# The low parts of split table rows in attention: the subtraction on GpSimd in place of VectorE

## The edit

The 38 subtractions that make the low parts in attention are issued by GpSimd in a loop of its own, each as soon as its high part is made. VectorE's order in attention keeps everything else. The other stages that split table pieces are not touched.

```diff
     def low(self, dve, i):
         r, b = i % len(self.raw), i % len(self.cut)
         dve.wait_ge(self.high_made, i + 1)
         self.nc.vector.tensor_tensor(self.cut[b][:, 1, :], self.raw[r], self.cut[b][:, 0, :], ALU.subtract).then_inc(self.low_made, 1)
+
+    def low_on_gpsimd(self, pool, i):
+        r, b = i % len(self.raw), i % len(self.cut)
+        pool.wait_ge(self.high_made, i + 1)
+        self.nc.gpsimd.tensor_tensor(self.cut[b][:, 1, :], self.raw[r], self.cut[b][:, 0, :], ALU.subtract).then_inc(self.low_made, 1)
...
                     rows.move(sp, 0, count, count)
                     rows.all_stored(sp, count)
 
+                @block.gpsimd
+                def _(pool):
+                    for i in range(count):
+                        rows.low_on_gpsimd(pool, i)
+
...
                             dve.wait_ge(av_done, m + 1)
                             nc.vector.tensor_copy(MIX[:, g, i * P:i * P + P], O[m % 2]).then_inc(out_copied, 1)
-                        if 2 <= n < STEPS + 2:
-                            for i in range(due(n - 2), due(n - 1)):
-                                rows.low(dve, i)
```

## What the kernel has to compute

```python
def softmax_attend(q, k, v):
    s = jnp.einsum('bqhd,bkhd->bhqk', q, k).astype(jnp.float32) * MLA_SCALE
    p = jax.nn.softmax(s, axis=-1).astype(v.dtype)
    return jnp.einsum('bhqk,bkhd->bqhd', p, v)
...
    out_x = jnp.concatenate([att_x.reshape(...), gla_x], axis=-1) @ w_out
...
def peer_ffn(h, wq, k1, k2, u, v):
    ...
    ue = jnp.take(u, ib, axis=0)
    act = jax.nn.gelu(jnp.einsum('td,thkd->thk', hb, ue), approximate=False)
```

## The kernel as it stood

| what | value |
|---|---|
| median of three runs | 4365.14 us |
| the profiled execution's own time | 4366.11 us |
| its span in the trace | 4364.3 us |
| VectorE busy, whole span | 3194.6 us (73%) |
| GpSimd busy, whole span | 1639.4 us (38%) |
| window 356 to 486 us (attention's steps): TensorE busy | 110.02 us |
| VectorE busy there | 116.53 us |
| ScalarE busy there | 101.27 us |
| GpSimd busy there | 0.00 us |
| DMA share there | 0.83 |

### One profiled run, no edit

How to read it: one execution, slowest core, us unless ns; L and a number is a source line. 1 busy time by engine, 2 the same in 40 slices (tenths; PEclk the granted TensorE clock), 3 DMA queues, 4 the chain that set the end, 5 groups by cost and what they waited for, 6 DMA issues and landing times. The chain is left out here.

```text
span 4364.3 us, 59379 instructions
## 1 busy us (share of the span) xinstructions
PE 3709.9 (85%) x19545; PEld 1930.6 (44%) x19545; DVE 3194.6 (73%) x6186; ACT 1331.1 (30%) x1722; POOL 1639.4 (38%) x1191
## 2 busy tenths in 40 slices
PE   6898779789969595979999978977998888699996
PEld 1555565454525252434444423434555455344442
DVE  2547644539878787679999976853679898588887
ACT  0326521221212021222332215841234343233332
POOL 0400000230323233257777821202334435277774
PEclk8999989899989797989999989988999999799998
DMA  5946654585999898899999972122569888799995
GB/s 207 348 152 236 215 165 149 196 302 190 318 346 326 327 346 308 317 350 403 404 404 404 403 268 74 60 89 73 169 227 330 295 309 300 290 338 345 346 344 219
DMA packets 416426, 1188.55 MB, mean 272 GB/s; under 512 B 40112, under 2 KB 126960, under 8 KB 409584
## 3 DMA queue, kind: packets, MB, share of 16 engines
q1 hardware_dynamic: 241244, 639.88, 40.9%
q0 software_dynamic: 110592, 402.70, 25.6%
q10 hardware_dynamic: 64420, 143.77, 8.6%
HBM read 988.98 MB, written 197.23 MB: 272 GB/s over the span
## 5 line engine op out<-in xcount | busy, mean ns | idle before, releaser
L2094 PE MATMUL ex_R<-ex_vl,hh 128*128 128x512 f16 x1792 | 683.0, 381 | 0.0
L1664 PE MATMUL ca_A<-hh,ca_us 128*128 128x512 f16 x2048 | 625.2, 381 | 13.0 <-ACTq L1731 11.4
L2094 PE MATMUL ex_R<-hl,hh 128*128 128x512 f16 x1792 | 542.6, 382 | 81.6 <-DVE hh L2108 60.2
L1632 POOL DMA_INDIRECT ca_ug<-in_peer_u_rows,chosen_rows x288 | 286.1, 994 | 710.2 <-DVE ca_ug L1788 592.8
L2125 DVE SCALAR_TENSOR_TENSOR ex_sum<-ex_vg,ex_share,ex_sum 128x1024 f32<-128x1024 f32 x384 | 493.1, 1284 | 9.8 <-DVE ex_share L2117 6.0
L2022 POOL DMA_INDIRECT ex_vg<-in_peer_v_rows,ex_index x384 | 374.4, 975 | 204.5 <-DVE ex_ar L2103 97.9
L1788 DVE SCALAR_TENSOR_TENSOR ca_ug<-ca_ug,ca_hp 128x1024 f32<-128x1024 f32 x288 | 346.1, 1216 | 107.7 <-DMA ca_ug<-in_peer_u_rows,chosen_rows 106.0
L1664 PE MATMUL ca_A<-hh,ca_uh 128*128 128x384 f16 x1024 | 343.7, 336 | 78.1 <-DVE ca_ul L1758 55.2
L1705 ACT ACTIVATE ca_ga<-ca_A 128x512 f32<-128x512 f32 (+1 forms) x256 | 139.4, 544 | 832.9 <-PE ca_A L1664 753.9
L1664 PE MATMUL ca_A<-hl,ca_us 128*128 128x512 f16 x1024 | 390.7, 382 | 0.0
L2133 DVE TENSOR_TENSOR ACC<-ACC,ex_R 128x512 f32<-128x512 f32 x448 | 305.7, 682 | 112.4 <-PE ex_R L2094 109.2
(11 more groups left out here) (384 smaller groups left out, 7123.3 us busy)
## 6 DMA issues: line engine op xcount, KB each, us to landing
ex_vr<-in_peer_v SPq DMA_DIRECT2D x256, 512.0 KB, 9.5
ca_us<-u_parts SPq DMA_DIRECT2D x128, 512.0 KB, 6.3
ca_ur<-in_peer_u SPq DMA_DIRECT2D x128, 512.0 KB, 5.5
gates<-ca_stage ACTq DMA_DIRECT2D x28, 2048.0 KB, 11.8
acts<-ca_ga ACTq DMA_DIRECT2D x128, 256.0 KB
ex_gr<-gates SPq DMA_DIRECT2D x32, 1024.0 KB
ex_ar<-acts SPq DMA_DIRECT2D x128, 256.0 KB, 11.5
acts<-ca_ga ACTq DMA_DIRECT2D x128, 192.0 KB, 4.0
```

Of the source, the lines that this page charges most:

```text
L1632: nc.gpsimd.indirect_dma_start(ug[x % UG][:, :], None, u_rows, bass.IndirectOffsetOnAxis(ap=chosen_rows[:, x:x + 1], axis=0)).then_inc(ug_ ...
L1664: last = nc.tensor.matmul(A[b][:, a:a + w], lhs[:, k, :], rhs[:, k, a:a + w], start=(k == 0 and x == 0), stop=(k == KD - 1 and x == 2))
L2094: last = nc.tensor.matmul(R[(NP * q + y) % BANKS][:, :], lhs[q][:, x, o:o + P], rhs[q][:, x, h * 512:h * 512 + 512], start=(x == 0 and n = ...
```

## Timing with the edit

The kernel needs nearly the same time, 0.17% more.

The changed kernel takes 4372.19 us, the kernel before 4365.01 us (medians of 20 runs each): 7.2 us more, a ratio of 1.0017 with a 95% interval of 1.0011 to 1.0023. The interval lies above 1, so the changed kernel is slower, by about 0.17%.

The account below looks back on a forecast made before the run. Attention was taken as a loop between ScalarE and VectorE, with most of the subtraction in VectorE's idle time. Long pairs +5 us, short steps even and scaling +10 us led to 4380 us, range 4362 to 4425.

Parts of the forecast that it names:

- The saving: VectorE in attention: losing the subtraction saves about 0.18 us where it lengthens a step, some 3 us over 16 long pairs.
- The wait: VectorE's next normalising waits 0.6 us for GpSimd's subtraction; long pairs take 6.47 us, not 6.04; 12 of 16, about +5 us.
- The short steps: Attention's short steps come out even, neither gaining nor losing time from the move to GpSimd.
- The one-number scaling ahead of the exponential: VectorE's scaling, begun about when the high part ends, waits for GpSimd in one of five, 1.4 us each: +10 us.

Follow-up runs that it names:

- the two traces of the change: The changed kernel traced once, then traced again without an edit; the second execution took 4372.59 us, against a median of 4372.19 us for the changed kernel.

## Looking back

### Why the prediction was right in direction and too high

The prediction was 4380 us, between 4362 and 4425, and slower; measured were 4372.19 us against 4365.01, ratio 1.0017 (1.0011 to 1.0023). The direction and the cause were foreseen, the loss was about half of the forecast, and the ratio fell within 0.2%, which had been given a chance of 0.30, and not beyond it, which had 0.63. The main cause is that VectorE's normalising in attention waits inside its instruction while GpSimd's 2.13 us subtraction runs: the 48 normalisings take 41.6 us in the changed kernel and 25.6 before. With GpSimd subtracting only half the columns, and the other half left out, all long normalisings were back at 0.62 us and the kernel took 4360.79 us, beside 4363.02 before the change (ratio 1.0001, 0.9989 to 1.0012: the loss is gone, a gain is not shown).

- The saving: most of the subtraction was said to lie in VectorE's idle time, so that taking it away saves only 0.18 us where it lengthens a step, some 3 us in the long steps (768 keys) and a few more in the short (256 keys). Right in kind. VectorE was rid of 46.2 us, and its idle time ahead of the reciprocal grew from 8.8 to 41.7 us. With half the columns left to GpSimd, 24 of 31 long steps took 2.91 to 3.00 us in place of 2.93 and 3.11 in turn, and the 47 steps became 3.2 us shorter: 1.1 us in the long steps, where two others came out over 0.4 us longer, and 2.1 in the short.
- The wait: the normalising was to wait for GpSimd's whole instruction, so that a pair of long steps takes 6.47 us in place of 6.04, +5 us in all. Right in kind, a little high for one pair: 2.93 + 3.42 = 6.35 us. The drawn-out normalising ends 0.42 us after GpSimd and not a whole 0.62, so part of its own time passes while it waits. Twelve pairs were counted; 16 and 14 long normalisings were drawn out, and the long steps cost 6.5 and 4.0 us in the two traces of the change. A normalising of another form, which adds zeros read from PSUM, was not drawn out beside GpSimd in any of 48 steps, though 21 overlapped a subtraction. The Trainium skill (SBUF — State Buffer, Who interferes with whom) says that a tensor_scalar in a two-port mode contends with GpSimd and that an operation with at most one SBUF input outside those modes does not. The runs agree: the tensor_scalar took 1.11 us beside GpSimd against 0.62 alone, the other form 1.01 us always. The 512 numbers by which the long shape exceeds the short cost the first form 0.27 us and the other 0.53, so the first runs at about twice the rate. At the whole kernel's time that form shows nothing clear of noise: 4381.89 us with GpSimd subtracting, 4383.21 with VectorE.
- The short steps were said to come out even. Wrong: they cost 3.3 and 3.9 us. Ten of 16 short normalisings were drawn out, to as much as 1.67 us in place of 0.35, as a short step of 1.7 us ends before a subtraction of 2.13 us does.
- The one-number scaling ahead of the exponential was said to wait for the subtraction in one step of five: +10 us. This term failed. All 48 scalings took 153 to 155 ns, also the 29 that ran wholly beside GpSimd. The term is 0.

The forecast sum was 5 + 10 = 15 us. What the two traces show is 6.5 and 4.0 for the long steps, 3.3 and 3.9 for the short and nothing for the scaling: 9.8 and 8.0 us, of which a part is time of TensorE at its lower clock. The scaling's 10 us are more than the whole excess of the forecast over the measured 7.2; the short steps, counted as nothing, made up part of it again. That these two misses partly cancel is luck. The medians' 7.2 us lie a little below both traces. The whole spans of the two traces are 13.5 and 6.5 us longer than the one before, so outside attention's steps they differ from it by +3.7 and -1.5 us; what makes that scatter was not settled.

### What to carry to other kernels

Moving work from VectorE to GpSimd shortens a loop only where the work was on the path that sets the step and VectorE's remaining instructions do not wait for the moved one; look at which of them sit on the loop that sets the step and whether they are drawn out beside GpSimd anywhere in the trace. A longer instruction without idle time ahead of it can be a wait: compare minimum and maximum of a group of one shape. If the moved work cannot be placed between two such instructions, make it shorter than the gap; here about 1.4 us lay between the start of the subtraction and the next long normalising, so 1.16 us fitted and 2.13 us did not.

### What the runs showed of the hardware that was not expected

- A tensor_scalar on one number per partition (128x1) was not held up by GpSimd: 48 of 48 took 153 to 155 ns, 29 of them wholly beside its subtraction, while the same operation on 256 and 768 numbers waited, up to 1.67 us.
- A normalising that waited ended 0.42 us (768 keys) or 0.15 us (256 keys) after GpSimd, though alone it takes 0.62 and 0.35 us: about 0.2 us of its time passed within the wait.
- Where two subtractions followed each other without a gap (4.26 us together), the waiting normalising went in between them: in both traces of the change, four times each with 256 keys, it ended 0.15 us after the first, 1.98 us ahead of the second's end.
